# VectorE's order through the attention stage: splits of weight chunks one unit earlier, taps moved to the last pair of heads, and one modulation product behind the transposes

## The chip, the cores and the metric

The kernel runs on one core of one Trainium2 chip. A core has TensorE (PE, with its weight loads PEld), VectorE (DVE), ScalarE (ACT), GpSimd (POOL) and SyncE (SP, which here only starts DMAs). The metric is the device time of one execution in microseconds; three runs of the kernel before took 3443.1, 3442.5 and 3451.76 us, with a median of 3443.1 us.

## The reference, cut to what matters

One inference step through two trunk layers (DEPTH = 2) over 512 latent and 128 context tokens with 1024 features. In each layer a modulated RMS norm feeds one input projection, shared by three mixers: differential attention, multi-scale pooling and a depthwise convolution. Their outputs are gated, merged and projected. Then an expert layer follows, which the change leaves alone.

```python
mod = einsum('bd,de->be', silu(cvec), w_ada) + b_ada      # sh1, sc1, g1, sh2, sc2, g2
h = rms_norm(x, rms1_g) * (1 + sc1) + sh1
q, k, v, up, uc = split(h @ w_in)
q, k = rms_norm(q, q_norm_g), rms_norm(k, k_norm_g)       # 8 heads, two halves of 64 each
q, k = axial_rope(q), axial_rope(k)                       # latent tokens only
p = softmax(q @ k.T * 64 ** -0.5)                         # one map for each half
o = (p[:, 0] - lam * p[:, 1]) @ v
z = conv(glu(uc), conv_w, width=31) + conv_b              # 512 channels, depthwise
```

## The kernel before, in words

Each layer has a front part (norm, the pooling and convolution columns of the projection), then the attention stage, then merge, output projection and experts. The change lies in the attention stage, which runs twice, once per layer.

**Pairs, units, chunks.** The eight heads are worked in four pairs (`g` = 0 to 3, `PAIRS`). A pair has ten units (`i` = 0 to 9): two heads times five blocks of 128 queries; units 0 to 3 and 5 to 8 are latent, 4 and 9 are context and small. While a pair is attended, TensorE also computes the projections of the next pair (`n = g + 1`) between the attention steps. These are three chunks of 256 columns, `3n`, `3n+1` and `3n+2`: query and key of one head, of the other head, and the values of both. Each chunk has five tiles (`tile(c, t)`), one per 128 tokens, of 24 matmuls each. The last pair has no next one, so there TensorE has attention alone. Since float32 products are made from two parts, a chunk that has landed in `raw` is first cast to its high part by ScalarE (`split_high`, L493, into `w_hi`) and then subtracted to its low part by VectorE (`split_low`, L854, into `w_lo`).

**One unit** goes through four engines. TensorE makes the scores (L1400, L1403 for context units). VectorE takes their maxima (`maxima`, L974 or L976, then L977). ScalarE takes the exponentials of both maps (L633). VectorE weighs and adds the maps (`combine`, L984 to L986, into `probs`). TensorE transposes them (`turn_probs`, L1413), ScalarE copies the transposes out (`map_out`, L643), TensorE multiplies by the values (`values`, L1424), and ScalarE copies the result (`value_out`, L649). TensorE's program has, for unit i: scores of unit i+1, one piece of other work, transposes of unit i, another piece, values of unit i, and transposes of rotated queries and keys (`part`, L1376 to L1382).

**Beside this** VectorE has the sums of squares of a head (`sums_of`, L949 and L950), the scaling by their roots (`scale_of`, L955 and L957), its part of the rotation (`rope_of`, L966; GpSimd adds the rest in L419 to L422 as soon as that is done), and the depthwise convolution: 124 taps per layer, each an instruction over 655 columns (`conv(n)` issues the next n of them, L942 and L944). The results of the convolution are needed only after the last pair. TensorE has `ada(a)` (L1312): 16 matmuls of 2 columns for part of the modulation, whose result VectorE adds to the bias in `add_mods_of(a)` (L847).

**What sets the order.** There is no scheduler. Every engine runs its own program in the order of the code, and semaphores between engines hold back an instruction and all behind it on that engine. For VectorE the order is the list of calls in the loop over `g` and `i`, between `maxima(g, i)` and `combine(g, i)`; for TensorE it is the loop with `tile`, `ada`, `turn_probs` and `values`. ScalarE casts the chunks of the next pair in its own units 0, 3 and 6:

```python
exponentials(g, i)
if i: value_out(g, i - 1)
if i in (2, 3, 4): turned_out(2 * g + 1, i - 2)
if more:
    if i == 0: split_high((3 * n + 1) % 2, 0)
    if i == 3: split_high((3 * n + 2) % 2, 0); roots_of(2 * n)
    if i == 6: squares_of(2 * n + 1); split_high((3 * n + 3) % 2, 0)
map_out(g, i)
```

## Time and profile before

| | |
|---|---|
| median of three runs | 3443.1 us |
| the profiled execution's own time | 3443.1 us |
| its span | 3441.3 us |
| attention stage, pair 1 of layer 0 | 97.43 us (373.81 to 471.24) |
| last pair, layer 0 / layer 1 | 51.63 / 51.11 us |
| busy over the span: PE, DVE, ACT, POOL | 90%, 58%, 43%, 14% |

A line of a timeline has the start in us from the start of the span, the duration in us, engine, source line, operation, what is written and read, and how many instructions of the kind are merged in it. In brackets stands how long the engine was idle before it and who released it. All line numbers are those of the kernel before.

### The profile page before, as it was taken

Reading aid. Unit: us, or ns where it says so; the run is one execution under the profiler, and the core shown is the slowest. Engines: PE = TensorE matmul, PEld = TensorE weight load, DVE = VectorE, ACT = ScalarE, POOL = GpSimd, SP = SyncE. Lnnn points to the kernel's source line nnn. Section 1 sums busy time; section 2 is a strip of 40 time slices with the busy share of each in tenths; the row PEclk is TensorE's granted clock in tenths of the full one; section 3 lists DMA queues with packets and bytes.
Section 4 is the critical chain, followed back from the end, with each engine's and each line's share of the span. In section 5 each row is a group of like instructions: output and inputs, shape, how many; then the busy total and the mean of one; then the engine's idle time right before and its main releaser. Section 6 shows DMA issues by size and latency. Waiting matters only on the chain.

```text
span 3441.3 us, 43751 instructions
## 1 busy us (share of the span) xinstructions
PE 3097.9 (90%) x17304; PEld 2395.2 (70%) x17304; DVE 1981.0 (58%) x1902; ACT 1463.2 (43%) x1586; POOL 465.2 (14%) x258
## 2 busy tenths in 40 slices
PE   5999998899995899999859999988999949999997
PEld 2978886588884566666529788866888835666664
DVE  2157767411125688988721577773111347888886
ACT  3223444311113577767532234443111236777774
POOL 0311111000000112122103111110000010222211
PEclk8998988899998899999989989998999979999998
DMA  6142221031114799999651422210211157999994
GB/s 215 65 137 67 73 76 38 0 115 63 62 55 176 270 379 368 375 371 373 235 194 64 136 70 72 80 34 31 87 62 62 56 212 282 371 372 372 370 378 170
DMA packets 275360, 601.13 MB, mean 175 GB/s; under 512 B 13648, under 2 KB 165360, under 8 KB 274448
## 3 DMA queue, kind: packets, MB, share of 16 engines
q1 hardware_dynamic: 261872, 549.09, 44.2%
q0 software_dynamic: 10272, 34.26, 3.8%
q10 hardware_dynamic: 3072, 15.73, 1.1%
q8 instruction: 107, 1.75, 0.2%
q14 instruction: 37, 0.30, 0.0%
HBM read 570.71 MB, written 28.31 MB: 174 GB/s over the span
## 4 chain that ended last, share of the span: by engine, by line
PE 83%; DVE 7%; DMA 3%; ACT 3%; issue 2%; POOL 1%; SPq 0%; DVEq 0%; ACTq 0%; PEldq 0%; POOLq 0%
PE ps L1261 20%; PE ps L1262 19%; PE ps L1263 19%; PE ps L1299 8%; PE ps L1312 2%; PE ps L1424 2%; PE ps L1400 2%; PE ps L1325 2%; DVE zc L944 2%; DMA raw<-in_w_ada 1%; DMA xg<-h_dram,next_token 1%; PE ps L1413 1%; PE ps L1342 1%; PE ps L1586 1%; DVE stats L974 1%
## 5 line engine op out<-in xcount | busy, mean ns | idle before, releaser
L1261 PE MATMUL ps<-h_hi,w_hi 128*128 128x320 f32 x1408 | 447.8, 318 | 74.0 <-DVE h_lo L899 46.4
L1176 DVE TENSOR_TENSOR m_lo<-m_raw_b,m_hi 128x2048 fp32r<-128x2048 f32 x192 | 439.4, 2289 | 73.3 <-ACT m_hi L786 70.9
L1176 DVE TENSOR_TENSOR m_lo<-m_raw_a,m_hi 128x2048 fp32r<-128x2048 f32 x192 | 438.8, 2288 | 69.7 <-ACT m_hi L786 67.6
L786 ACT CAST m_hi<-m_raw_b 128x2048 fp32r<-128x2048 f32 x192 | 367.1, 1912 | 179.0 <-PE ps L1263 179.0
L1262 PE MATMUL ps<-h_lo,w_hi 128*128 128x320 f32 x1408 | 440.8, 313 | 0.0
L1263 PE MATMUL ps<-h_hi,w_lo 128*128 128x320 f32 x1408 | 440.4, 313 | 0.0
L786 ACT CAST m_hi<-m_raw_a 128x2048 fp32r<-128x2048 f32 x192 | 366.4, 1911 | 164.5 <-PE ps L1263 161.5
L1261 PE MATMUL ps<-m_hi,xs_hi 128*80 128x512 f32 x1024 | 409.4, 400 | 3.3 <-DVE xs_lo L1191 3.3
L1262 PE MATMUL ps<-m_lo,xs_hi 128*80 128x512 f32 x1024 | 406.3, 397 | 0.0
L1263 PE MATMUL ps<-m_hi,xs_lo 128*80 128x512 f32 x1024 | 404.5, 395 | 0.0
L854 DVE TENSOR_TENSOR w_lo<-raw,w_hi 128x2048 fp32r<-128x2048 f32 x68 | 158.3, 2328 | 409.6 <-ACT w_hi L493 409.1
L493 ACT CAST w_hi<-raw 128x2048 fp32r<-128x2048 f32 x68 | 129.2, 1901 | 495.0 <-DMA raw<-in_w_gate 336.3
L1261 PEld LDWEIGHTS ps<-h_hi,w_hi 128*128 128x128 f32 x1408 | 269.7, 192 | 81.8 <-issue 80.2
L1261 PE MATMUL ps<-w_hi,h_hi 128*128 128x256 f32 x960 | 294.9, 307 | 5.2 <-ACT qk_m L605 2.3
L1262 PE MATMUL ps<-w_lo,h_hi 128*128 128x256 f32 x960 | 284.6, 296 | 0.0
L1263 PE MATMUL ps<-w_hi,h_lo 128*128 128x256 f32 x960 | 284.1, 296 | 0.0
L1262 PEld LDWEIGHTS ps<-h_lo,w_hi 128*128 128x128 f32 x1408 | 269.6, 191 | 1.6
L1263 PEld LDWEIGHTS ps<-h_hi,w_lo 128*128 128x128 f32 x1408 | 269.3, 191 | 0.0
L944 DVE SCALAR_TENSOR_TENSOR zc<-zc,small 128x655 f32<-128x655 f32 x240 | 256.3, 1068 | 6.8 <-DVE w_lo L854 0.5
L1261 PEld LDWEIGHTS ps<-w_hi,h_hi 128*128 128x128 f32 x960 | 198.0, 206 | 23.1 <-issue 17.6
L1263 PEld LDWEIGHTS ps<-m_hi,xs_lo 128*80 128x80 f32 x1024 | 152.7, 149 | 86.9 <-issue 2.3
L1261 PEld LDWEIGHTS ps<-m_hi,xs_hi 128*80 128x80 f32 x1024 | 153.1, 150 | 85.5 <-DVE xs_lo L1191 3.8
(249 smaller groups left out, 5028.3 us busy)
## 6 DMA issues: line engine op xcount, KB each, us to landing
m_raw_a<-in_w SPq DMA_DIRECT2D x192, 1024.0 KB, 7.2
m_raw_b<-in_w SPq DMA_DIRECT2D x192, 1024.0 KB, 7.3
raw<-in_w_ada SPq DMA_DIRECT2D x96, 512.0 KB, 4.6
raw<-in_w_in SPq DMA_DIRECT2D x72, 512.0 KB, 4.6
raw<-in_w_gate SPq DMA_DIRECT2D x48, 512.0 KB, 6.4
raw<-in_w_proj_a SPq DMA_DIRECT2D x16, 512.0 KB, 4.5
raw<-in_w_out SPq DMA_DIRECT2D x16, 512.0 KB, 4.7
x_dram<-x ACTq DMA_DIRECT2D x2, 2560.0 KB, 7.8
```

The source lines that it names most:

```text
L493: nc.scalar.copy(w_hi[:, slot], raw[:, rslot]).then_inc(s["hi_done"], 1)
L786: nc.scalar.copy(m_hi[:, n % RING], m_raw(slot)).then_inc(s["m_high"], 1)
L854: nc.vector.tensor_tensor(w_lo[:, slot], raw[:, rslot], w_hi[:, slot].bitcast(F32), ALU.subtract).then_inc(s[f"split{slot}"], 1)
L944: link(nc.vector.scalar_tensor_tensor(dst, src, w, dst, ALU.mult, ALU.add))
L1176: nc.vector.tensor_tensor(m_lo[:, r], m_raw(slot), m_hi[:, r].bitcast(F32), ALU.subtract).then_inc(s["msplit"], 1)
L1261: pe.matmul(out, wh, xh, start=first, stop=False, skip_group_check=True)
L1262: pe.matmul(out, wh, xl, start=False, stop=False, skip_group_check=True)
L1263: return pe.matmul(out, wl, xh, start=False, stop=last, skip_group_check=True)
L1299: ins = pe.matmul(ps[:, 4 * u + 2 * j + c, 0:b - a], raw[:, rslot, k, j * P:(j + 1) * P], src[:, k, a:b], start=(k == 0), stop=(k == kt - 1))
L1312: ins = pe.matmul(ada_at(a)[:, 2 * j:2 * j + 2], raw[:, 1, k, j * P:(j + 1) * P], cs[:, k, :], start=(k == 0), stop=(k == KT - 1))
L1325: ins = pe.matmul(flat[0:2, bass.ds(at, CW)], cs[:, k, :], raw[:, rslot, k, :], start=(k == 0), stop=(k == KT - 1))
L1400: pe.matmul(ps[:, 2 * m + c, 0:HALF], q[m], keys[m][:, a:a + HALF], start=True, stop=True).then_inc(s["s_done"], 1)
```

## The change

In VectorE's program `split_low` moves from units 1, 4 and 7 to units 0, 3 and 6 of the first three pairs. `add_mods_of` moves to directly behind `maxima` in units 3 and 6, `rope_of(2n+1)` moves from unit 9 to unit 8, and the taps are dealt out anew: 30 instead of 36 before the first pair, 18 instead of 26 in each of the first three, 40 instead of 10 in the last (four per unit instead of one). In the part before the first pair `add_mods_of(0)` and `add_mods_of(1)` go directly behind `sums_of`. In TensorE's program `ada(3n+2)` of unit 7 goes from in front of `turn_probs` to behind it. No instruction is added or dropped.

```diff
--- before.py
+++ after.py
@@ -989,18 +989,16 @@
                 split_low(1, 0)
                 conv(8)
                 sums_of(0)
-                conv(2)
+                add_mods_of(0)
                 split_low(0, 0)
                 scale_of(0)
                 rope_of(0)
-                add_mods_of(0)
                 conv(8)
                 sums_of(1)
-                conv(2)
+                add_mods_of(1)
                 split_low(1, 0)
                 scale_of(1)
-                add_mods_of(1)
-                conv(16)
+                conv(14)
                 add_mods_of(2)
                 for g in range(PAIRS):
                     n, more = g + 1, g + 1 < PAIRS
@@ -1009,37 +1007,33 @@
                         if g == 0 and i == 0:
                             rope_of(1)
                         if not more:
-                            conv(1)
+                            conv(min(4, PAIRS * TAPS - taps[0]))
                         else:
                             if i == 0:
-                                conv(4)
-                            if i == 1:
+                                split_low((3 * n + 1) % 2, 0)
                                 conv(2)
-                                split_low((3 * n + 1) % 2, 0)
-                            if i in (2, 5):
-                                conv(4)
+                            if i in (1, 2, 5):
+                                conv(3)
                             if i == 3:
+                                add_mods_of(3 * n)
                                 sums_of(2 * n)
-                                conv(2)
-                                add_mods_of(3 * n)
+                                split_low((3 * n + 2) % 2, 0)
                             if i == 4:
-                                split_low((3 * n + 2) % 2, 0)
                                 scale_of(2 * n)
                                 rope_of(2 * n)
                             if i == 6:
-                                conv(3)
                                 add_mods_of(3 * n + 1)
+                                split_low((3 * n + 3) % 2, 0)
+                                conv(1)
                             if i == 7:
                                 sums_of(2 * n + 1)
-                                split_low((3 * n + 3) % 2, 0)
                                 conv(2)
                             if i == 8:
                                 add_mods_of(3 * n + 2)
                                 scale_of(2 * n + 1)
-                                conv(3)
+                                rope_of(2 * n + 1)
                             if i == 9:
-                                rope_of(2 * n + 1)
-                                conv(2)
+                                conv(4)
                         combine(g, i)
                 assert taps[0] == PAIRS * TAPS
 
@@ -1531,8 +1525,6 @@
                                 ada(3 * n + 1)
                             if i == 6:
                                 tile(3 * n + 2, 1)
-                            if i == 7:
-                                ada(3 * n + 2)
                             if i == 8:
                                 tile(3 * n + 2, 2)
                             if i == 9:
@@ -1545,6 +1537,8 @@
                                 tile(3 * n + 1, 2 * i - 4)
                             if i == 5:
                                 tile(3 * n + 2, 0)
+                            if i == 7:
+                                ada(3 * n + 2)
                             if i == 8:
                                 tile(3 * n + 2, 3)
                         values(g, i)
```

VectorE's program, unit 0 of the second pair (g = 1), before. `ps` holds the scores, `zc` is the convolution's buffer, `stats` holds maxima and sums, and s_expd is the semaphore of the exponentials:

```order
L974 TENSOR_REDUCE stats<-ps 128x2 [waits s_s_done]
L977 TENSOR_SCALAR stats<-stats 128x2 [waits s_dve]
L942 TENSOR_SCALAR zc<-zc,small 128x655
L944 SCALAR_TENSOR_TENSOR zc<-zc,small 128x655 [waits s_dve] x3
L984 RECIPROCAL stats<-stats 128x1 [waits s_expd,s_dve]
L985 TENSOR_SCALAR stats<-stats,first_sums 128x1 [waits s_dve]
L986 SCALAR_TENSOR_TENSOR probs<-probs,stats 128x640 [waits s_dve]
```

The same unit after the change; s_hi_done counts ScalarE's casts:

```order
L974 TENSOR_REDUCE stats<-ps 128x2 [waits s_s_done]
L977 TENSOR_SCALAR stats<-stats 128x2 [waits s_dve]
L854 TENSOR_TENSOR w_lo<-raw,w_hi 128x2048 [waits s_hi_done]
L944 SCALAR_TENSOR_TENSOR zc<-zc,small 128x655 [waits s_split1]
L944 SCALAR_TENSOR_TENSOR zc<-zc,small 128x655 [waits s_dve]
L984 RECIPROCAL stats<-stats 128x1 [waits s_expd,s_dve]
L985 TENSOR_SCALAR stats<-stats,first_sums 128x1 [waits s_dve]
L986 SCALAR_TENSOR_TENSOR probs<-probs,stats 128x640 [waits s_dve]
```

The split (L854) now stands between maxima and combine of unit 0, where four taps stood and now two stand; before, it came in unit 1.

VectorE's program, unit 6 of the first pair (g = 0), before; s_ada is the semaphore of the modulation product:

```order
L974 TENSOR_REDUCE stats<-ps 128x2 [waits s_s_done]
L977 TENSOR_SCALAR stats<-stats 128x2 [waits s_dve]
L944 SCALAR_TENSOR_TENSOR zc<-zc,small 128x655
L944 SCALAR_TENSOR_TENSOR zc<-zc,small 128x655 [waits s_dve] x2
L847 TENSOR_TENSOR mods<-ps,small 128x4 [waits s_ada,s_dve]
L984 RECIPROCAL stats<-stats 128x1 [waits s_expd]
L985 TENSOR_SCALAR stats<-stats,first_sums 128x1 [waits s_dve]
L986 SCALAR_TENSOR_TENSOR probs<-probs,stats 128x640 [waits s_dve]
```

The same unit after the change:

```order
L974 TENSOR_REDUCE stats<-ps 128x2 [waits s_s_done]
L977 TENSOR_SCALAR stats<-stats 128x2 [waits s_dve]
L847 TENSOR_TENSOR mods<-ps,small 128x4 [waits s_ada]
L854 TENSOR_TENSOR w_lo<-raw,w_hi 128x2048 [waits s_hi_done]
L944 SCALAR_TENSOR_TENSOR zc<-zc,small 128x655 [waits s_split0]
L984 RECIPROCAL stats<-stats 128x1 [waits s_expd,s_dve]
L985 TENSOR_SCALAR stats<-stats,first_sums 128x1 [waits s_dve]
L986 SCALAR_TENSOR_TENSOR probs<-probs,stats 128x640 [waits s_dve]
```

The modulation now comes first, then the split that was in unit 7, and one tap instead of three. Unit 3 is of the same kind: maxima, modulation, sums of squares, split, combine, with no tap.

TensorE's program, unit 7 of the second pair, before (the rows are transposes of queries, scores of unit 8, modulation product, transposes of probabilities, values, and part of the next head's transposes):

```order
L1376 MATMUL ps<-ident,qk_a 128x128 x4
L1400 MATMUL ps<-qk_t_odd 128x320 x4
L1312 MATMUL ps<-cs,raw 128x2 x16
L1413 MATMUL ps<-ident,probs 128x128 x5
L1424 MATMUL ps<-attn_t,v_odd 128x128 x5
L1381 MATMUL ps<-ident,qk_a 128x128 x2
```

After the change, whose file is six lines shorter up to here:

```order
L1370 MATMUL ps<-ident,qk_a 128x128 x4
L1394 MATMUL ps<-qk_t_odd 128x320 x4
L1407 MATMUL ps<-ident,probs 128x128 x5
L1306 MATMUL ps<-cs,raw 128x2 x16
L1418 MATMUL ps<-attn_t,v_odd 128x128 x5
L1375 MATMUL ps<-ident,qk_a 128x128 x2
```

The modulation product (L1312 before, L1306 after) has changed places with the transposes of the probabilities of unit 7.

## Rows read from the trace of the kernel before

**Rows 1.** The page's chain that ended last, share by engine.

```profile
PE 83%; DVE 7%; DMA 3%; ACT 3%; issue 2%; POOL 1%; SPq 0%; DVEq 0%; ACTq 0%; PEldq 0%; POOLq 0%
```

**Rows 2.** Windows: stretch, us, PE, PEld, DVE, ACT, POOL busy, clock, DMA, GB/s.

```profile
373.81:471.24 97.43, 93.36 (x677) 85.29 (x678) 70.43 (x93) 43.06 (x86) 16.52 (x12) 0.89 0.23 71
567.97:619.60 51.63, 34.70 (x198) 24.65 (x198) 34.42 (x60) 23.70 (x62) 0.54 (x1) 0.87 0.01 3
2278.59:2329.70 51.11, 33.67 (x198) 23.58 (x198) 34.35 (x60) 23.76 (x62) 0.55 (x1) 0.90 0.01 3
```

**Rows 3.** Timeline of VectorE, pair 1, unit 0: start, us, what.

```profile
373.81 1.49 DVE L974 TENSOR_REDUCE stats<-ps 128x2 f32<-128x1280 f32 x1 [5.31 <-PE ps L1400]
...
375.41 0.62 DVE L942 TENSOR_SCALAR zc<-zc,small 128x655 f32<-128x655 f32 x1
...
378.87 0.16 DVE L984 RECIPROCAL stats<-stats 128x1 f32<-128x1 f32 x1
...
379.38 0.89 DVE L986 SCALAR_TENSOR_TENSOR probs<-probs,stats 128x640 f32<-128x640 f32 x1
```

**Rows 4.** Timeline of TensorE, transposes of probabilities in units 3, 6 and 0.

```profile
317.97 0.71 PE L1413 MATMUL ps<-ident,probs 128*128 128x128 f32 x5
...
347.66 0.71 PE L1413 MATMUL ps<-ident,probs 128*128 128x128 f32 x5
...
381.50 0.71 PE L1413 MATMUL ps<-ident,probs 128*128 128x128 f32 x5
```

**Rows 5.** Timelines of VectorE and GpSimd: splits, taps, rope.

```profile
276.67 8.56 DVE L944 SCALAR_TENSOR_TENSOR zc<-zc,small 128x655 f32<-128x655 f32 x4
...
281.17 3.35 POOL L422 TENSOR_TENSOR qk_a<-qk_a,qk_b 128x1280 f32<-128x1280 f32 x1
...
317.10 2.29 DVE L854 TENSOR_TENSOR w_lo<-raw,w_hi 128x2048 fp32r<-128x2048 f32 x1 [1.33 <-ACT w_hi L493]
...
389.14 3.71 DVE L944 SCALAR_TENSOR_TENSOR zc<-zc,small 128x655 f32<-128x655 f32 x4
```

**Rows 6.** Timeline of ScalarE, casts of units 3, 6 and 0.

```profile
315.16 1.90 ACT L493 CAST w_hi<-raw 128x2048 fp32r<-128x2048 f32 x1
...
344.41 1.89 ACT L493 CAST w_hi<-raw 128x2048 fp32r<-128x2048 f32 x1
...
377.23 1.92 ACT L493 CAST w_hi<-raw 128x2048 fp32r<-128x2048 f32 x1
```

**Rows 7.** Timeline of TensorE, two of its longest waits in the stage.

```profile
286.71 1.33 PE L1413 MATMUL ps<-ident,probs 128*128 128x128 f32 x5 [5.03 <-DVE probs L986]
...
598.29 1.50 PE L1400 MATMUL ps<-qk_t_odd 64*128 64x320 f32 x8 [2.38 <-ACT probs L633]
```

**Rows 8.** Timelines of TensorE and VectorE, pair 0, units 7 to 9.

```profile
352.18 3.73 PE L1312 MATMUL ps<-cs,raw 128*128 128x2 f32 x32
...
356.33 1.49 DVE L957 TENSOR_TENSOR qk_m<-qk_m,stats 128x1280 f32<-128x1280 f32 x1
...
357.30 2.50 PE L1424 MATMUL ps<-attn_t,v_even 128*128 128x128 f32 x10 [0.78 <-ACT attn_t L643]
...
363.76 0.71 PE L1413 MATMUL ps<-ident,probs 128*128 128x128 f32 x5
...
371.18 0.27 PE L1413 MATMUL ps<-ident,probs 128*128 128x128 f32 x1
```

**Rows 9.** Timeline of VectorE, last pair, the wait ahead of combine.

```profile
588.08 0.16 DVE L984 RECIPROCAL stats<-stats 128x1 f32<-128x1 f32 x1 [0.99 <-ACT probs L633]
```

**Rows 10.** Timeline of TensorE before pair 0, a wait for the modulation.

```profile
235.35 0.36 PE L1261 MATMUL ps<-w_hi,h_hi 128*128 128x256 f32 x1 [0.62 <-DVE mods L847]
```

**Rows 11.** Windows of 5 us, columns as in rows 2.

```profile
285.00:290.00 5.00, 3.29 (x16) 3.29 (x17) 4.82 (x8) 1.93 (x4) 1.11 (x2) 0.53 0.12 41
...
585.00:590.00 5.00, 3.21 (x26) 2.58 (x25) 3.87 (x9) 3.03 (x7) 0.00 (x0) 1.00 0.01 3
...
600.00:605.00 5.00, 4.22 (x17) 3.42 (x18) 3.64 (x6) 2.52 (x6) 0.00 (x0) 0.50 0.00 0
```

## The prediction

> **What bounds the kernel now.** I read first the page's chain that ended last, then the windows over the attention stages, then the timelines of VectorE, ScalarE and TensorE through one pair of heads. The chain lies 83% on TensorE and 7% on VectorE [rows 1]. The windows say where VectorE counts. In pair 1 of layer 0, which stands for the first three pairs of both layers, TensorE is busy 93.36 of 97.43 us, VectorE only 70.43 [rows 2]: TensorE sets the pace and VectorE has slack. In the last pair, which has no projection tiles, TensorE is busy 34.70 of 51.63 us [rows 2]: there each unit is a chain scores, maxima, exponentials, combine.
>
> A VectorE order has one deadline per unit: `combine` of unit i must end before TensorE reaches the transposes of the probabilities (L1413) of the same unit. All that stands between `maxima` and `combine` in that unit, waits included, must fit in front of it. In pair 1, unit 0, maxima starts at 373.81, its two instructions take 1.60 us (to the tap at 375.41), combine starts at 378.87 and ends at 380.27 (1.40 us) [rows 3]; TensorE transposes at 381.50 with no idle time before it [rows 4]. So 1.2 us are spare.
>
> **Part 1: the splits one unit earlier.** `split_low` subtracts a chunk that ScalarE has cast. ScalarE's order is unchanged, and it casts in units 0, 3 and 6, after the exponentials of that unit. Before, VectorE took these chunks up in units 1, 4 and 7; now it does so in 0, 3 and 6, in front of `combine`, and so waits for the cast. A split takes 2.29 us, a tap 0.93 (four in 3.71) [rows 5].
>
> - Unit 0: the cast starts at 377.23 and takes 1.92 [rows 6], end 379.15. Then split 2.33 with its step, two taps 1.87, combine 1.40: 384.80. TensorE wanted it at 381.50: it stalls 3.35 us.
> - Unit 3: cast 315.16 + 1.90 = 317.06 [rows 6], split to 319.40, combine to 320.80; transposes wanted at 317.97 [rows 4]: 2.9 us.
> - Unit 6: cast 344.41 + 1.89 = 346.30 [rows 6], split, one tap, combine: 350.98; wanted at 347.66 [rows 4]: 3.35 us.
>
> The casts of units 3 and 6 stand behind outputs of the unit before, so a later TensorE moves them too: the stalls add up and no earlier one pays for a later one. Queued behind the waiting split are combine and the next maxima, and behind these ScalarE's next exponentials and TensorE's next scores, which is why the whole unit shifts. Bounds for each: 0 if the cast came in time, and the full difference as above; I take the full one, since all three casts have their time in a row.
>
> Pair 0, unit 0 differs: GpSimd's three rope instructions run beside it, the last from 281.17 for 3.35 us, and four taps take 8.56 us there instead of 3.71 [rows 5]. TensorE already idles 5.03 us [rows 7]. The split must wait for its cast, in which time GpSimd gets on, but two taps fewer follow: I work it out to 1.6 us later than now (bounds: two slowed taps less, −4.3, to a full stall, +3.35).
>
> **Part 2: units 7 to 9.** `ada(3n+2)` (L1312, 3.73 us) moves behind the transposes of unit 7 [rows 8]. VectorE's unit 7 after combine of unit 6: maxima 1.60, sums 1.60 (a reduction as long as maxima's), two taps 1.85, combine 1.40, 6.4 us in all; the transposes take 0.5, ada 3.7: ada ends 10.6 us after combine(6). In unit 8 VectorE now waits for ada, then adds 0.2, scales 1.8 (1.49 and a reciprocal) [rows 8], ropes 1.5 (as wide as the scaling) and combines in 2.5, an estimate from the 1.40 and the rest of a GpSimd instruction beside it: 16.6 us. Before, transposes of unit 8 stood 363.76 − 347.66 = 16.1 us after those of unit 6 [rows 4, 8]: +0.55. In unit 9 four taps beside the rest of GpSimd's rope, estimated at 7.3 between the 3.71 and the 8.56 [rows 5], with maxima 0.5 and combine 0.9: 8.7 us against 371.18 − 363.76 = 7.4 [rows 8]: +1.2. What ada now hides is the 0.78 us for which TensorE waited for the copy of the transposes [rows 8]; it is inside the sum. Bounds for units 7 to 9: −0.8 to +3.
>
> **Part 3: taps.** A layer has 124. Six leave the part before pair 0, eight leave each of pairs 0 to 2, and 30 go to pair 3, which has four per unit instead of one. In pairs 0 to 2 this frees 7.4 us of VectorE each and gives nothing, as TensorE is the bound. In pair 3, VectorE waits 0.99 us for the exponentials behind its one tap [rows 9]; that hides one more tap. The cycle of a latent unit becomes 1.60 + 3.73 + 1.40 − 0.08 = 6.65 us, of a context unit about 5.1; eight and two of them, with 0.3 for a scores wait, are 63.7 us against 51.63 and 51.11 [rows 2]: +12.3 per layer. Bounds: 30 taps uncovered, +27.8; all covered by waits, 0. The row's 0.99 us says how much is covered, so I stay by 12.3.
>
> **Part 4: `add_mods` ahead of the head's work before pair 0.** It removes two waits of TensorE, 0.62 us and another like it [rows 10], but rope of head 0 comes 1.1 us later, and the tiles that need its output wait about 0.85: −0.3 net (bounds −1.2 to +1). The mods at unit 3 now wait for `ada(3n)` some 2 us; the later cast hides that.
>
> **Sum.** Pair 0: 1.6 + 2.9 + 3.35 + 0.55 + 1.2 = 9.6. Pairs 1 and 2: 3.35 + 2.9 + 3.35 + 1.75 = 11.35 each. Pair 3: 12.3. Before them: −0.3. Together 44.3 us a layer, 88.6 us for two layers.
>
> **The clock.** After TensorE's idle 5.03 us the granted clock of 285 to 290 us was 0.53, so 2.3 us of those 5 were lost, and after the idle 2.38 us up to 598.29 it was 0.50 in 600 to 605 [rows 7, 11]; a share of about 0.5 is the 1.2 GHz level. So new stalls of 3 us can cost more than their length. Ten of them (unit 0 of pairs 1 and 2, unit 3 of all) stand ahead of tiles and six ahead of a further wait that absorbs most. At 2.8 us for the ten and 0.6 for the six it is 32 us; the lower end is 0, since dense tiles run up to each of these stalls, unlike those before the gaps in the rows, and 585 to 590 us passed at 1.00 with TensorE busy only 3.21 of 5 us [rows 11]. I take 10 us, nearer the lower end.
>
> The Trainium skill, "TensorE: Matmul & The Clock Gate", section "HAM oscillation — how this bites in real kernels", says that an idle array is put back to half clock and that what follows starts there, again after each wait. The two rows above agree. By that rule each new stall pays, which is the third rival.
>
> The Trainium skill, "SBUF — State Buffer", section "SBUF: two separate sides", has VectorE's two-input work and GpSimd exclude each other for whole instructions. The 8.56 us for four taps agrees with most of this [rows 5]. By the rule taken strictly unit 9 would be a microsecond or so longer a pair, some 6 us in all.
>
> The profiled execution took 3443.1 us, its span 3441.3, and the median before is 3443.1. So 3443.1 + 88.6 + 10 = 3541.7; I say 3540.
>
> **Rivals.**
> 1. *The freed VectorE time pays (faster).* The mechanism is pair 0, unit 0, where TensorE idles on VectorE's taps [rows 7], and the 0.78 us behind each third ada. If the casts were ready when a split is reached and pair 3's taps hid in its idle time, the gain would be 4 us per layer at unit 0, 6 × 0.8 and twice 1.2: 15 us, 3428. It decides only if the cast of unit 0 ends before about 375.9 (381.50 less split, taps and combine); it starts at 377.23 [rows 4, 6]. Chance 0.03.
> 2. *No stall from the casts; only pair 3 pays.* If ScalarE ran ahead of what its row shows, 2 × 12.3 less some 6 is +19: 3462. Against it: the cast of unit 0 stands behind exponentials that need this unit's maxima. Chance 0.06.
> 3. *Every stall also drops the clock.* 88.6 + 32 = 121: 3564. For it are the two clock rows, against it the dense work around. Chance 0.18.
> 4. *The change does nothing measurable*, if both gains and stalls were smaller than read: 0.03.
>
> My forecast has 0.70. Its own range is 3515 to 3565. With half of rival 3 and some of what lies between it and rival 2, the range is 3500 to 3575. A difference under 0.3% can hardly be told from none here. Slower: 0.70 + 0.18 + 0.06 = 0.94; the same 0.03; faster 0.03.
>
> **What would show it.** In the changed profile TensorE's transposes of probabilities in units 0, 3 and 6 of pairs 1 and 2 should show 3.0 to 3.4 us idle, released by VectorE, and the split before them waiting on ScalarE. Pair 1 should last about 109 to 115 us instead of 97.4, and pair 3 about 64 instead of 51.6 with nearly no VectorE idle. Total idle of TensorE before the transposes was some 7 us a layer, mostly the 5.03 of rows 7, and should be 45 or more. I am wrong if the splits find their cast done, if pair 3 stays under 57 us, or if the granted clock in pairs 0 to 2 falls below about 0.85, which would be rival 3.

## The result, and the profile after

The changed kernel takes 3552.91 us (median of 4 runs, 3549.48 to 3556.07), the kernel before 3446.77 us on the same chip. The ratio is 1.0307, with a 95% interval of 1.0287 to 1.0327: 106 us slower. The forecast was 3540 us, with a range of 3500 to 3575. The profiled execution took 3556.94 us, its span 3555.1; the two profiled spans lie 113.8 us apart, a little more than the medians, and all sums over stages below are between profiled executions.

Line numbers of TensorE's code are 6 less than before (transposes L1407, scores L1394, `ada` L1306, tiles L1255 to L1257); VectorE's are the same up to L986.

The chain that ended last, which answers to [rows 1], has moved from TensorE towards VectorE and now names the split:

```profile
PE 78%; DVE 11%; ACT 3%; DMA 3%; issue 2%; POOL 1%; SPq 0%; DVEq 0%; ACTq 0%; PEldq 0%; POOLq 0%
PE ps L1255 18%; PE ps L1256 18%; PE ps L1257 18%; PE ps L1293 8%; DVE zc L944 3%; PE ps L1306 3%; PE ps L1418 2%; PE ps L1394 2%; PE ps L1319 2%; DVE probs L986 1%; DVE w_lo L854 1%; PE ps L1407 1%; DMA raw<-in_w_ada 1%; DMA xg<-h_dram,next_token 1%; PE ps L1336 1%
```

The windows of pair 1 and of the two last pairs, which answer to [rows 2] with the same columns (stretch, length, busy time of PE, PEld, DVE, ACT and POOL, granted clock, DMA share, GB/s). The granted clock is the mean share of its full clock that TensorE had; it has two levels, 1.00 (2.4 GHz) and 0.50 (1.2 GHz), so 0.67 means that it was at the lower one for two thirds of the time:

```profile
384.40:494.73 110.33, 97.10 (x677) 88.01 (x678) 66.58 (x85) 43.52 (x86) 15.72 (x11) 0.88 0.21 63
602.50:669.50 67.00, 44.39 (x198) 31.57 (x198) 60.88 (x90) 24.04 (x62) 0.00 (x0) 0.67 0.00 0
2376.20:2443.20 67.00, 44.67 (x198) 31.74 (x198) 60.77 (x90) 24.00 (x62) 0.00 (x0) 0.65 0.00 0
```

Pair 1 lasts 110.33 us instead of 97.43. TensorE does the same 677 matmuls in it, but is idle for 13 us instead of 4. VectorE has less work than before (66.58 us instead of 70.43) and is still what TensorE waits for: the order within a unit decides, not the sum. In the last pair VectorE is busy 60.88 of 67.00 us and has become the bound, and the granted clock is 0.67 and 0.65 instead of 0.87 and 0.90.

The timeline of VectorE, pair 1, unit 0, which answers to [rows 3]:

```profile
384.40 1.49 DVE L974 TENSOR_REDUCE stats<-ps 128x2 f32<-128x1280 f32 x1 [2.58 <-PE ps L1394]
385.93 0.17 DVE L977 TENSOR_SCALAR stats<-stats 128x2 f32<-128x2 f32 x1
389.78 2.29 DVE L854 TENSOR_TENSOR w_lo<-raw,w_hi 128x2048 fp32r<-128x2048 f32 x1 [3.68 <-ACT w_hi L493]
392.22 1.84 DVE L944 SCALAR_TENSOR_TENSOR zc<-zc,small 128x655 f32<-128x655 f32 x2
...
394.60 0.89 DVE L986 SCALAR_TENSOR_TENSOR probs<-probs,stats 128x640 f32<-128x640 f32 x1
```

The split stands right behind maxima and waits 3.68 us for ScalarE's cast. Only then come the split, the taps and combine (which ends at 395.5). The timeline of TensorE, transposes of probabilities, which answers to [rows 4]: units 0, 3 and 6 of pair 0, then of pair 1.

```profile
284.30 1.33 PE L1407 MATMUL ps<-ident,probs 128*128 128x128 f32 x5 [5.33 <-DVE probs L986]
317.31 1.16 PE L1407 MATMUL ps<-ident,probs 128*128 128x128 f32 x5 [2.87 <-DVE probs L986]
354.32 0.77 PE L1407 MATMUL ps<-ident,probs 128*128 128x128 f32 x5 [3.33 <-DVE probs L986]
...
395.54 0.89 PE L1407 MATMUL ps<-ident,probs 128*128 128x128 f32 x5 [3.28 <-DVE probs L986]
428.89 0.76 PE L1407 MATMUL ps<-ident,probs 128*128 128x128 f32 x5 [2.87 <-DVE probs L986]
464.29 1.33 PE L1407 MATMUL ps<-ident,probs 128*128 128x128 f32 x5 [3.35 <-DVE probs L986]
```

Pair 2 has 3.29, 2.86 and 3.33 us, and layer 1 repeats all nine within 0.02. The groups of instructions over the whole span (busy us, mean ns, idle time before them and who ended it) say the same. Before, the transposes had 14.6 us of idle time ahead of them and the splits 409.6; of the transposes' 85.9 us now, 19 lie in the two last pairs.

```profile
L1407 PE MATMUL ps<-ident,probs 128*128 128x128 f32 x336 | 69.3, 345 | 85.9 <-DVE probs L986 85.8
L854 DVE TENSOR_TENSOR w_lo<-raw,w_hi 128x2048 fp32r<-128x2048 f32 x68 | 158.8, 2336 | 523.9 <-ACT w_hi L493 523.8
```

Where the 113.8 us between the profiled executions lie, from maxima of unit 0 to maxima of the next pair's unit 0, and for the last pair to the end of combine of its unit 9:

| us | pair 0 | pair 1 | pair 2 | pair 3 |
|---|---|---|---|---|
| before, layer 0 | 100.16 | 97.43 | 96.73 | 51.64 |
| after, layer 0 | 114.10 | 110.33 | 107.80 | 66.97 |
| before, layer 1 | 99.29 | 95.17 | 89.25 | 51.07 |
| after, layer 1 | 112.50 | 106.61 | 108.49 | 67.00 |

The eight stretches together are 680.7 us before and 793.8 after, +113.1; all the rest is 2760.6 and 2761.3. Of the 81.8 us in pairs 0 to 2, windows give 53.2 as more idle time of TensorE and 28.6 as more busy time for the same 4056 matmuls (547.6 to 576.2).

Where in these pairs the granted clock falls to 0.50 also changed. Before, it fell 18 times over both layers: 16 times 2.4 to 4.8 us after the start of an `ada`, and twice at the wait of pair 0, unit 0. Now it falls 30 times: 13 times 2.0 to 4.9 us after the start of an `ada`, and 17 times within 1.4 us of the end of one of the 18 stalls of units 0, 3 and 6. Only in unit 3 of pair 1, layer 1, did it stay up.

### The profile page after: what moved, and what is told of

It reads as the page before. It is cut to its first block, busy times and chain, and to the rows that moved or that the text cites. A ratio compares the mean times of both kernels' runs of the same rounds, so it can differ in the third digit from the quotient of the medians.

```text
span 3555.1 us, 43733 instructions
## 1 busy us (share of the span) xinstructions
PE 3149.1 (89%) x17304; PEld 2430.6 (68%) x17304; DVE 1993.5 (56%) x1902; ACT 1466.0 (41%) x1586; POOL 473.4 (13%) x258
## 4 chain that ended last, share of the span: by engine, by line
PE 78%; DVE 11%; ACT 3%; DMA 3%; issue 2%; POOL 1%; SPq 0%; DVEq 0%; ACTq 0%; PEldq 0%; POOLq 0%
PE ps L1255 18%; PE ps L1256 18%; PE ps L1257 18%; PE ps L1293 8%; DVE zc L944 3%; PE ps L1306 3%; PE ps L1418 2%; PE ps L1394 2%; PE ps L1319 2%; DVE probs L986 1%; DVE w_lo L854 1%; PE ps L1407 1%; DMA raw<-in_w_ada 1%; DMA xg<-h_dram,next_token 1%; PE ps L1336 1%
## 5 line engine op out<-in xcount | busy, mean ns | idle before, releaser
L1255 PE MATMUL ps<-h_hi,w_hi 128*128 128x320 f32 x1408 | 447.7, 318 | 73.9 <-DVE h_lo L899 46.0
L854 DVE TENSOR_TENSOR w_lo<-raw,w_hi 128x2048 fp32r<-128x2048 f32 x68 | 158.8, 2336 | 523.9 <-ACT w_hi L493 523.8
L1257 PE MATMUL ps<-h_hi,w_lo 128*128 128x320 f32 x1408 | 440.2, 313 | 0.0
L1255 PE MATMUL ps<-m_hi,xs_hi 128*80 128x512 f32 x1024 | 409.0, 399 | 3.3 <-DVE xs_lo L1185 3.3
L1257 PE MATMUL ps<-m_hi,xs_lo 128*80 128x512 f32 x1024 | 404.4, 395 | 0.0
L1255 PEld LDWEIGHTS ps<-h_hi,w_hi 128*128 128x128 f32 x1408 | 269.6, 191 | 81.7 <-issue 80.2
L1255 PE MATMUL ps<-w_hi,h_hi 128*128 128x256 f32 x960 | 300.6, 313 | 3.9 <-ACT qk_m L605 3.3
L1257 PE MATMUL ps<-w_hi,h_lo 128*128 128x256 f32 x960 | 287.9, 300 | 0.0
L1257 PEld LDWEIGHTS ps<-h_hi,w_lo 128*128 128x128 f32 x1408 | 269.2, 191 | 0.0
L1255 PEld LDWEIGHTS ps<-w_hi,h_hi 128*128 128x128 f32 x960 | 203.5, 212 | 21.6 <-issue 14.9
L1257 PEld LDWEIGHTS ps<-m_hi,xs_lo 128*80 128x80 f32 x1024 | 152.7, 149 | 86.8 <-issue 2.3
L1255 PEld LDWEIGHTS ps<-m_hi,xs_hi 128*80 128x80 f32 x1024 | 152.8, 149 | 85.6 <-DVE xs_lo L1185 3.8
```

What stands on the lines that cost most here:

```text
L854: nc.vector.tensor_tensor(w_lo[:, slot], raw[:, rslot], w_hi[:, slot].bitcast(F32), ALU.subtract).then_inc(s[f"split{slot}"], 1)
L1255: pe.matmul(out, wh, xh, start=first, stop=False, skip_group_check=True)
L1257: return pe.matmul(out, wl, xh, start=False, stop=last, skip_group_check=True)
```

## The experiments

Each ratio is to the kernel before, run on the same chip beside it.

**1. The splits back in units 1, 4 and 7.** The changed kernel otherwise.

```diff
 if i == 0:
-    split_low((3 * n + 1) % 2, 0)
     conv(2)
 if i in (1, 2, 5): conv(3)
+if i == 1: split_low((3 * n + 1) % 2, 0)
...   # the other two go from unit 3 to 4 and from unit 6 to 7
```

> The changed kernel with the three splits of a pair put back into units 1, 4 and 7; taps, modulation and ada stay as changed. Waits theory: the stalls of units 0, 3 and 6 go, 2 x 3.3 + 3 x 2.9 + 3 x 3.3 = 25 us a layer, and some 5 us where pair 0 starts, so 60 to 75 us less than 3553: 3478 to 3493, about 1.012 of before; TensorE shows no wait over 1 us before the transposes of units 3 and 6. Rival, that the forty taps in the last pair are what costs: it moves by less than 30 us and stays above 3520.

Measured: 3481.63 us, 1.0116 [1.0092, 1.0139], 71 us less than with the whole change. The waits of units 0, 3 and 6 are gone; unit 7, with the split back in it and no `ada` ahead of its transposes, now waits 1.5 us in each pair. Windows over pairs 0 to 2 of both layers:

```profile
272.80:558.20 285.40, 270.79 (x2028) 247.26 (x2028) 204.27 (x254) 129.99 (x257) 56.29 (x38) 0.93 0.23 72
2005.10:2292.80 287.70, 272.92 (x2028) 249.70 (x2028) 204.24 (x254) 129.85 (x257) 56.29 (x38) 0.92 0.23 72
```

Three pairs take 285.4 and 287.7 us instead of 332.2 and 327.6, with the granted clock at 0.93 and 0.92 instead of 0.88 and 0.89. The last pairs stay at 67.55 and 67.27 us. So the place of the splits is what lengthens pairs 0 to 2, and the last pair is a loss of its own.

**2. The last pair back to one tap a unit.** Its 30 taps go to units 1, 2 and 5 of pairs 0 to 2 and to the part before.

```diff
 if not more:
-    conv(min(4, PAIRS * TAPS - taps[0]))
+    conv(1)
...
 if i in (1, 2, 5):
-    conv(3)
+    conv((6, 7, 4)[(1, 2, 5).index(i)])
```

> The changed kernel with one tap per unit in the last pair, as before; the thirty taps go to the part before pair 0 and to units 1, 2 and 5 of the first three pairs, where VectorE has 2.5 to 5.9 us to spare; splits stay early. Waits theory: the last pairs fall from 67 to about 52 us each and nothing else moves: 24 to 32 us less, 3521 to 3529. Rival, that taps cost nothing once the splits wait: under 10 us. Rival, that taps cost all: below 3480.

Measured: 3522.63 us, 1.0222 [1.0203, 1.0242], 30 us less. The last pairs are back at 51.62 and 52.72 us, and the taps hide in the other pairs (107.57 and 110.49 us in pairs 1 and 2 of layer 0).

**3. `ada(3n+2)` back in front of the transposes.** The changed kernel otherwise.

```diff
-if i == 7: ada(3 * n + 2)      # behind turn_probs
+if i == 7: ada(3 * n + 2)      # ahead of turn_probs
```

> The changed kernel with the modulation product of unit 7 back in front of the transposes. Waits theory: it then covers VectorE's unit 7 again, about 1 us a pair at most, so 3 to 10 us less: 3543 to 3550. Rival, that the move helped by the 0.8 us wait it hides: 5 us more, 3558.

Measured: 3566.02 us, 1.0349 [1.0329, 1.0368]: slower than the whole change by 13 us, and both expectations missed. The timeline of TensorE, transposes of units 6 and 7, pair 0 of layer 1:

```profile
2135.34 1.31 PE L1407 MATMUL ps<-ident,probs 128*128 128x128 f32 x5 [3.34 <-DVE probs L986]
2146.93 1.31 PE L1407 MATMUL ps<-ident,probs 128*128 128x128 f32 x5
2149.02 2.51 PE L1418 MATMUL ps<-attn_t,v_even 128*128 128x128 f32 x10 [0.78 <-ACT attn_t L643]
```

Here 11.6 us lie between the starts of the two transposes, and in the changed kernel (below) 7.2. Most of that is only `ada` itself, which lies between the two here and behind the second there:

```profile
2130.42 1.33 PE L1407 MATMUL ps<-ident,probs 128*128 128x128 f32 x5 [3.34 <-DVE probs L986]
2137.58 0.77 PE L1407 MATMUL ps<-ident,probs 128*128 128x128 f32 x5
2142.99 2.48 PE L1418 MATMUL ps<-attn_t,v_even 128*128 128x128 f32 x10
```

The stretch from the transposes of unit 6 to those of unit 8 holds the same work in both. Over the six pairs it takes 125.3 us here and 112.7 in the changed kernel, so the 13 us lie there. Of the 12.7 us, 5.2 are idle time of TensorE: with `ada` in front, the transposes gain nothing, since VectorE is done in time once the split has left unit 7, and TensorE waits 0.78 us for ScalarE's copy ahead of values(7), which `ada` behind the transposes covers. The other 7.4 are more busy time for the same matmuls. In two of the six pairs the changed kernel has a granted clock of 0.82 and 0.83 in this stretch, where this one has 0.68; why the clock stays up there is open.

**4. The stalls of units 0, 3 and 6 filled.** 22 matmuls of 256 columns (2.80 us), whose results nothing uses, stand ahead of TensorE's wait for combine in these units.

```diff
+for _ in range(22 if more and i in (0, 3, 6) else 0):
+    pe.matmul(ps[:, 5, 2 * P:4 * P], h_hi[:, 0, 0:P], h_hi[:, 0, 0:CW], ...)
 pe.wait_ge(s["a_ready"], unit + 1)
```

> The changed kernel with 22 extra matmuls of 256 columns, whose result nobody reads, ahead of TensorE's wait for the combined map in units 0, 3 and 6 of the first three pairs: 2.6 us of work inside each stall of 2.9 to 5.3 us at the upper clock. If the stalls cost only their length, the time stays at 3553, or rises by up to 10 where the extra work is run at the lower clock. If they also lower the clock of the work behind them, as my clock term of 10 to 32 us says, it falls by 8 to 30 us, and the granted clock of the first three pairs rises from 0.85 to 0.91 towards 0.93 or more.

Measured: 3547.62 us, 1.0294 [1.0271, 1.0317]; the interval overlaps that of the changed kernel, and pairs 0 to 2 took 658.5 us together instead of 659.8. The trace says why so little came of it. Where the stall was filled, the clock behind it stayed up: it is at 1.00 behind 17 of the 18 units 0, 3 and 6, all but unit 0 of pair 0 in layer 0, where 2.3 us of wait were left. A window behind unit 6 of pair 1:

```profile
462.50:466.50 4.00, 3.21 (x23) 2.27 (x22) 3.90 (x6) 3.74 (x8) 0.00 (x0) 1.00 0.52 135
```

The changed kernel has 0.50 in such a window (shown in the next section), so the drop of the clock behind a stall comes from the stall. Taking off the added matmuls (18 times 2.80 us, 50.4), TensorE was busy 562.9 us in pairs 0 to 2 instead of 576.2: 13.2 us came back. But 11.9 us were lost again in waits. The largest is new: in unit 7 TensorE now arrives early and waits 1.77 us, until 0.1 us after VectorE's combine, in each pair. And the granted clock over the pairs rose only to 0.90 and 0.91, since it still falls around each `ada`, for longer than before.

**5. The `ada` move alone**, made to the kernel before.

> The kernel before with one edit, the modulation product of unit 7 behind the transposes. By my prediction it hides a wait of 0.8 us in each of six pairs: 4 to 6 us less than before, ratio 0.998 to 0.999. Rival, from the run with ada put back, where the move was worth 13 us: 10 to 14 us less here too, ratio 0.996 to 0.997. If the 13 us were only there because TensorE runs at the lower clock behind the stall of unit 6, it is the former.

Measured: 3461.05 us, 1.0055 [1.0035, 1.0075]: slower, where both theories had it faster. The timeline of TensorE, transposes of unit 7 in pairs 0 and 1:

```profile
358.93 0.76 PE L1413 MATMUL ps<-ident,probs 128*128 128x128 f32 x5 [1.54 <-DVE probs L986]
458.34 0.77 PE L1413 MATMUL ps<-ident,probs 128*128 128x128 f32 x5 [1.53 <-DVE probs L986]
```

With the split still in unit 7 VectorE has sums, split and two taps ahead of combine there. TensorE used to do `ada` in that time and now waits 1.5 us with `ada` still to do, six times in the kernel. The 0.78 us ahead of values(7) are hidden, as forecast. The two together make 4.6 us more idle time between the transposes of units 6 and 8, and the matmuls there take 3.7 us more, of some 18 us in all (3443.7 was the time before on that chip). What makes the rest is open: where the same edit is undone in experiments 9 and 10, only 6 and 7 us come back. The edit has one sign beside the late split and the other beside the early one.

**6. The splits alone**, moved to units 0, 3 and 6 in the kernel before, with its four taps still behind the split of unit 0.

> The kernel before with one edit, the three splits of a pair in units 0, 3 and 6, in unit 0 with its four taps behind it. Waits theory: combine of unit 0 now comes 5.2 us late in pairs 1 and 2 and some 3 in pair 0, unit 3 2.9, unit 6 2.4 (its taps lie ahead of the split, inside the wait): 30 us a layer, 60 to 75 us in all, 1.017 to 1.022 of before. Rival, that the stalls need the changed taps as well: under 1.012.

Measured: 3536.13 us, 1.0264 [1.0243, 1.0285]: 92 us, more than the 60 to 75 expected. The waits came as expected: unit 0 stalls 7.1 us in pair 0, then 4.9 and 5.2, since four taps instead of two follow its split, unit 3 2.9 us and unit 6 2.4. Whole-span group of the transposes:

```profile
L1413 PE MATMUL ps<-ident,probs 128*128 128x128 f32 x336 | 65.3, 331 | 71.7 <-DVE probs L986 71.4
```

Idle time grew from 14.6 to 71.7, by 57 us, and the windows show TensorE busy 580.8 us over pairs 0 to 2 instead of 547.6: 33 us more for the same matmuls, at a granted clock of 0.87. The two are the 90 us by which these pairs grew, and the second is what the expectation left out.

**7 and 8. Two or one tap a unit in the last pair, the splits late.** Both have the `ada` move, no tap in unit 0 of pair 0, and in the part before pair 0 the mods directly behind the split. Within the pairs the mods of units 3 and 6 stand behind the taps, and rope of the second head stands in unit 9, as in the kernel before.

```diff
+t = [2] * 10 if not more else [2, 3, 5, 3, 0, 3, 4, 2, 0, 2] if g else [0, 4, 6, 4, 0, 3, 4, 2, 0, 2]
+conv(t[i])
+if i == 1: split_low((3 * n + 1) % 2, 0)
...   # 8: [1] * 10, five taps in unit 6 of pair 0, and nine more ahead of pair 0
```

> What the runs so far point to: ada behind the transposes, splits in units 1, 4 and 7, add_mods of the part before pair 0 directly behind the split there, no tap in unit 0 of pair 0 beside GpSimd's rope, two taps per unit in the last pair (20), 31 before pair 0, the rest in units 1, 2, 3, 5, 6, 7 and 9. Expected 6 us a layer less in pair 0 than before, 1.2 less ahead of it, 0.8 us for each ada, and the last pair at 51 to 56 us: 3425 to 3440 where before is 3446, ratio 0.993 to 0.998. If two taps in the last pair aren't covered, 3445 or more.

> As the run before with one tap per unit in the last pair and 40 taps ahead of pair 0. If VectorE has room ahead of pair 0 (36 taps left it waiting 3.4 us there, so four more just fit), the last pair takes 51 us and the whole is the fastest of all, 3420 to 3435; if the forty taps make TensorE wait for the first maxima, it is slower than the run with two.

Measured: 3437.17 us, 0.9980 [0.9967, 0.9993], and 3448.64 us, 1.0010 [0.9994, 1.0025]. The last pairs are as long with two taps (52.1, 51.6) as with one (51.8, 51.9), so one tap more is hidden there. The version with two is the faster; its interval lies just below the other's, and no experiment here says where the difference comes from.

**9. As 7, with `ada(3n+2)` ahead of the transposes again.**

> The kernel of e7 (splits in units 1, 4 and 7, two taps a unit in the last pair, the taps of before in the pairs else, mods early, rope in unit 8) with ada(3n+2) put back in front of the transposes of unit 7. Theory: with the split in unit 7 the ada matmuls cover TensorE's wait for VectorE, and without that cover e5 was 19 us slower than before; e7 carries the same edit, so it comes back here: 3437 - 10 to 19 = 3418 to 3427, a ratio of 0.992 to 0.995 to the kernel before. Rival: e7 already has its slack elsewhere (its pairs of 96 to 99 us are no longer than those of e5), so nothing is gained, 0.997 to 0.999.

(Rope of the second head stands in unit 9 in this kernel, not in unit 8.) Measured: 3430.09 us (12 runs), before 3442.49 (23 runs), 0.9964 [0.9951, 0.9978]: 12 us faster than the kernel before, and the best here. Its gain over 7 is about 6 us, between what the two theories said, but the two intervals overlap. Whole-span group of the transposes, window of the last pair of layer 0, and the window of pairs 0 to 2:

```profile
L1404 PE MATMUL ps<-ident,probs 128*128 128x128 f32 x336 | 58.7, 306 | 5.8 <-DVE probs L986 5.4
552.25:603.10 50.85, 33.54 (x198) 23.35 (x198) 43.36 (x70) 23.72 (x62) 0.54 (x1) 0.90 0.01 3
270.08:552.25 282.17, 271.68 (x2028) 248.60 (x2028) 213.16 (x272) 129.29 (x257) 55.34 (x37) 0.92 0.23 73
```

The idle time is 5.8 us instead of 14.6: the 5.03 us of pair 0, unit 0 [rows 7] are gone, since no tap stands beside GpSimd's rope there. With ten taps more than before (70 VectorE instructions against 60) the last pair is no longer.

**10. The changed kernel with both the splits and `ada` as before.**

> The kernel after with both the splits back in units 1, 4, 7 and ada(3n+2) back in front. The two edits alone gave -71 us (splits back) and +13 us (ada back). Theory that the ada move has one sign with the split in unit 6 and the other with it in unit 7: 3482 - 19 + 0..9 = 3463 to 3472, a ratio of 1.006 to 1.009. Rival, that the two edits simply add up: 3552.9 - 71 + 13 = 3495, a ratio of 1.015.

Measured: 3474.24 us, 1.0095 [1.0075, 1.0115]. It is a little above what the first theory had, and the 1.015 of the rival lies outside the interval: the two edits do not add up. What is left of the change (the taps, the mods, the rope) costs 32 us, and the last pairs, 67.29 and 67.28 us, are all of it. This kernel differs from that of experiment 3 in the splits alone, so with `ada` in front the early splits cost 1.0349 − 1.0095, 88 us.

**11. Two taps a unit in the last pair alone**, with ten fewer ahead of pair 0, in the kernel before.

> The kernel before with one thing changed: ten taps are moved from the part before pair 0 (16 in the last call there become 6) to the last pair, two a unit in place of one. Theory: a unit of the last pair has room for the second tap (e7 shows 52.1 and 51.6 us with two where before had 51.6 and 51.1), and VectorE's part before pair 0 ends earlier, but what pair 0 waits for there is mostly TensorE's: 0 to 5 us faster, a ratio of 0.9985 to 1.000. Rival: the ten taps lay on the path before pair 0 (some 8 us a layer): 3430, a ratio of 0.995.

Measured: 3445.83 us, 1.0010 [0.9994, 1.0025]. No difference. The last pairs take 51.62 and 50.94 us with two taps a unit; the ten taps ahead of pair 0 were hidden too. The rival's 0.995 is excluded.

**12. TensorE's waits in the last pair filled.** The changed kernel with 14 such matmuls as in 4 in units 0 to 7 of the last pair.

```diff
-turn_probs(g, i)
+turn_probs(g, i, 14 if not more and i < 8 else 0)
```

> The changed kernel with 14 more matmuls of 256 columns (1.8 us at the higher level of the clock; their results are overwritten and used by nothing) ahead of TensorE's wait for combine in units 0 to 7 of the last pair. It asks why the last pair with four taps takes 67.0 us where 63.7 were forecast: the granted clock there is 0.65 to 0.67. Theory, that the lower clock stretches scores and transposes on the chain beside VectorE's taps: the granted clock rises above 0.85, the last pairs last 64 to 65 us, the kernel 4 to 6 us less than after, a ratio of 1.029 to 1.030. Rival, that VectorE's work alone sets the pair (it is busy 60.88 us of 67.0) and the clock is hidden behind it: the clock rises, the last pairs stay at 66.5 to 67.5, a ratio of 1.031. Third, that the added matmuls at the lower clock end after combine: the last pairs grow to 70 or more.

Measured: 3537.37 us, 1.0270 [1.0247, 1.0293]. Windows of the last pairs:

```profile
594.24:657.96 63.72, 46.60 (x310) 37.28 (x310) 60.77 (x90) 23.59 (x62) 0.00 (x0) 0.92 0.00 1
2358.90:2422.64 63.74, 46.63 (x310) 37.31 (x310) 60.77 (x90) 23.59 (x62) 0.00 (x0) 0.92 0.00 1
```

The granted clock went from 0.67 and 0.65 to 0.92 in both, and the pairs from 67.0 us to 63.72 and 63.74. VectorE's work is the same. Its maxima of units 6, 7 and 8 now follow one another like this:

```profile
632.89 1.48 DVE L974 TENSOR_REDUCE stats<-ps 128x2 f32<-128x1280 f32 x1
639.54 1.48 DVE L974 TENSOR_REDUCE stats<-ps 128x2 f32<-128x1280 f32 x1
646.18 1.48 DVE L974 TENSOR_REDUCE stats<-ps 128x2 f32<-128x1280 f32 x1
```

and in the changed kernel those of units 5, 6 and 7 like this:

```profile
637.16 1.49 DVE L974 TENSOR_REDUCE stats<-ps 128x2 f32<-128x1280 f32 x1 [2.57 <-PE ps L1394]
643.81 1.48 DVE L974 TENSOR_REDUCE stats<-ps 128x2 f32<-128x1280 f32 x1
651.07 1.49 DVE L974 TENSOR_REDUCE stats<-ps 128x2 f32<-128x1280 f32 x1 [0.53 <-PE ps L1394]
```

6.65 us a unit against 6.65 and 7.26: the slow scores (L1394, 2.5 us for eight matmuls instead of 1.35) come too late for the next maxima in some units. Most of it is the wait ahead of unit 5 (the 2.57 us of the first line, 3.47 in layer 1), which is 0.45 us here. So 3.3 us of each last pair are the clock's. These 6.5 us are what the fill explains. The medians differ by 15, the profiled executions by 23.7, of which 9.4 lie in pairs 0 to 2 (650.4 us instead of 659.8) and the rest outside the attention stages, in both with the code unchanged.

## Why the prediction was right, and where its terms were off

- **The forecast as a whole.** Slower by more than 0.3% came true; 3552.9 us lies in the range and within the likeliest case's own. The sum was 98.6 us where 106 were measured. That it came so near is in part luck: the clock and the last pair were put too low, and the idle time of pairs 0 to 2 too high.
- **Stalls of units 0, 3 and 6.** Forecast 3.35, 2.9 and 3.35 us in pairs 1 and 2, measured 3.28, 2.87 and 3.35, each released by VectorE and with the split waiting on ScalarE. Experiment 1 shows that they come from the place of the split. Over all six pairs they are 52.0 us more than before, where the sum had 54.1. The transposes' idle time was to be 45 us a layer or more; it is 43, just short.
- **Pair 0, unit 0.** Forecast 1.6 us later. Counted from the start of maxima, combine ends after 13.94 us instead of 13.00, so 0.9 us later; the wait of TensorE there is 5.33 us instead of 5.03. The term was 0.7 too large.
- **Units 7 to 9.** Forecast +0.55 and +1.2 a pair. From the transposes of unit 6 to those of unit 8 it became +1.8 a pair (112.7 us over the six instead of 102.1), and from there to those of unit 9 +0.9. Unit 7 itself has no wait, and units 8 and 9 wait 0 to 0.9 us, 5.9 in all. The first term was too small for want of the clock: the stretch has a granted clock of 0.65 to 0.83, against 0.73 to 0.89 before. What I took as a small loss is still a gain beside the early split: without it the kernel is 13 us slower (experiment 3). The working compared the new order to that of the kernel before, in which the split is in unit 7; it did not ask what the old order of `ada` would cost in the new surroundings. In unit 9 the four taps take 5.98 us beside a GpSimd instruction of 3.26, where I had estimated 7.3:

```profile
485.28 0.61 DVE L942 TENSOR_SCALAR zc<-zc,small 128x655 f32<-128x655 f32 x1
485.93 5.33 DVE L944 SCALAR_TENSOR_TENSOR zc<-zc,small 128x655 f32<-128x655 f32 x3
...
485.42 3.26 POOL L422 TENSOR_TENSOR qk_a<-qk_a,qk_b 128x1280 f32<-128x1280 f32 x1
```

The last three taps take 5.33 us, where three take 2.78 without GpSimd (three quarters of the 3.71 in [rows 5]): 2.55 us more, while GpSimd's instruction runs beside them for 2.75 (485.93 to 488.68). The Trainium skill, "SBUF — State Buffer", section "SBUF: two separate sides", has a VectorE instruction with two SBUF inputs and a GpSimd one shut each other out for the whole instruction. By that an estimate is 2.78 + 2.75 = 5.5 us; the 5.33 of the trace nearly agrees. The microsecond a pair that the prediction had by this rule did not come: the step is +0.9 where 1.2 were forecast.
- **The last pair.** Forecast 63.7 us from VectorE's work; measured 67.0, and 63.72 and 63.74 when the clock is held up (experiment 12). The cycle of 6.65 us was right. What was missing is that TensorE, idle a third of the pair, drops to a granted clock of 0.65 to 0.67, and that its scores are on the chain.
- **The taps taken out of pairs 0 to 2** gave nothing, as said (experiment 2). **The mods ahead of the head's work** were put at −0.3; pair 0 of layer 0 starts 3.35 us sooner, outside the bounds of that step. But this start is no sharp measure: in the runs with the mods ahead it lies between 270.1 and 275.4 us, in those without (before, 5, 6, 11) between 273.7 and 277.5, and the number of taps ahead of it differs among them. Outside the attention stages the two kernels differ by 0.7 us, so it does not reach the total.
- **The clock** is the step that missed most. I took 10 us from a span of 0 to 32. TensorE's busy time in pairs 0 to 2 rose by 28.6 us for the same matmuls, and the last pairs lost 6.5 us to it, some 35 in all. The 28.6 is not a fixed price: over all kernels here, the same matmuls take 541 to 560 us in pairs 0 to 2 with the splits late (eight kernels) and 565 to 581 with them early (five, without experiment 4), on average 23 us more. A window 4 us long, right behind the stall of unit 6 in pair 1, has the clock at half:

```profile
465.00:469.00 4.00, 3.22 (x15) 2.82 (x15) 3.90 (x6) 2.32 (x6) 0.00 (x0) 0.50 0.49 125
```

So the third rival, that every stall also drops the clock, described the mechanism better than my forecast did: 17 of the 18 stalls did, and filling them kept the clock up behind 17 (experiment 4). My ground for the low value, that dense tiles run up to each stall, did not hold. The rule named ahead of that rival (the Trainium skill, "TensorE: Matmul & The Clock Gate", section "HAM oscillation — how this bites in real kernels"), by which a wait puts the array back to half clock and what follows starts there, is borne out by these stalls.

The total fell near the forecast since the idle time came smaller than summed: in pairs 0 to 2 it rose by 53.2 us where the sum had 64.6. The stalls of units 0, 3 and 6 are 2.1 us of that difference and the waits of units 8 and 9, 5.9 us instead of 10.5, are 4.6; the rest is waits at other places that became shorter. It may be that slower matmuls ahead of a wait use up part of it; no run separates that. The low clock could be bought off only in part: the fill of experiment 4 gave 13.2 us back and lost 11.9 in waits. The granted clock of 0.85, below which I had named rival 3 as true, was not reached: it is 0.88 and 0.89 over the three pairs.

The three parts can be priced one after the other, in steps of one edit: all but the splits and `ada` (experiment 10) 1.0095, then the splits (experiment 3) 1.0349, then `ada` (the whole change) 1.0307. That is 33 us, nearly all of them in the last pairs, 88 for the splits, and 14 back for `ada`. The splits' share depends on where `ada` stands: with it behind the transposes, taking the early splits out gains 71 us (experiment 1). Experiment 2 puts the last pair at 30 us. The rest of the change is about nothing.

## What to carry to other kernels

An engine that runs in program order pays for a wait with everything queued behind it, so put an instruction that waits for another engine behind the one that a third engine is waiting for, even if this engine has time to spare on average. Before filling idle time of an engine, count how much of it per unit is really waited out: here one more tap of 0.93 us a unit was free and three more were 15 us a pair. Price an edit in the surroundings in which it will stand: moving `ada` was worth −13 us beside the early split and cost 6 to 18 beside the late one. And count the clock with a wait: a stall of TensorE of 2.9 us or more cost its length and, in most cases here, a stretch at half clock behind it.

## What the runs showed of the hardware

- TensorE's granted clock fell to 0.50 at 17 of 18 stalls of 2.9 to 5.3 us, although it had been busy with dense tiles up to them. With the stalls filled it fell at one.
- It also fell without a long wait: 16 times in the kernel before, each 2.4 to 4.8 us after the start of an `ada`, whose 16 matmuls of 2 columns the trace counts as 32. The window below lies behind the `ada` of pair 1, unit 7; no wait there is longer than 0.78 us.

```profile
452.00:456.00 4.00, 3.22 (x15) 2.82 (x14) 3.89 (x4) 3.21 (x5) 0.00 (x0) 0.50 0.26 81
```

- Over the last pair the clock is 0.65 to 0.67 with TensorE busy 44 of 67 us, and 0.87 to 0.90 in the kernel before with it busy 34.7 of 51.6 us. The busy shares are alike (0.66 and 0.67), but the busy time is itself longer at the lower clock: it is the same 198 matmuls, spread over 67 us instead of 51.6.
- Matmuls whose results nobody needs raised it there to 0.92, and made the pair 3.3 us shorter without touching the engine that bounds it.
- Pairs with the same code, in one execution of the kernel before, took 89.25 us at a clock of 0.98 and 96.73 us at 0.89. Differences of a few us in one pair therefore say little, and sums over six still differ by 9 us from one kernel to another (experiment 12).
